# Probabilities times values of a banded attention in fp16 parts, with the two key tiles regrouped

## The diff under test

With u the unmasked transposed probabilities and c the causal mask, `c*u @ V_own + (1-c)*u @ V_prev` is written as `c*u @ (V_own - V_prev) + u @ V_prev`. Each factor is scaled by a power of two and split into a high and a low fp16 part, and of the four products of parts the three without low times low are taken: twelve fp16 products of 256 columns in place of four fp32 ones for each batch. ScalarE takes the high part of u from PSUM, VectorE subtracts it from the scaled u for the low part, and one VectorE multiplication masks both parts. GpSimd forms the difference of the value tiles and the parts of the values. The scale is undone in the products with the gate, which had the constant 0.5. The decode batch keeps its fp32 products.

```diff
+VALUE_BITS = SCORE_BITS + 1
+PROB_BITS = 12
...
-        PTc, PTp = take([2, GRP * P]), take([2, GRP * P])
+        PTc = take([2, GRP * P])
+        PTm, PTu = [x.bitcast(FP16).rearrange("p b (s n) -> p b s n", s=2) for x in (PTc, take([2, GRP * P]))]
...
 # TensorE, batch_pv
-                    for first_, (pt, v) in ((True, (PTc, vg[:, k, :])), (False, (PTp, vg[:, k - 1, :] if k else vmg[:, :]))):
-                        by_half = pt[:, k % 2, :].rearrange("p (u a n) -> p a u n", u=2, a=2)
-                        for a in range(2):
-                            last = mm(B3[HD * a:HD * (a + 1), 0:2 * P].rearrange("p (u n) -> p u n", u=2), v, by_half[:, a],
-                                      start=first_, stop=not first_)
+                    for w, pt in ((1, PTm), (0, PTu)):
+                        for x, y in ((0, 0), (1, 0), (0, 1)):
+                            by_half = pt[:, k % 2, x, :].rearrange("p (u a n) -> p a u n", u=2, a=2)
+                            for a in range(2):
+                                last = mm(B3[HD * a:HD * (a + 1), 0:2 * P].rearrange("p (u n) -> p u n", u=2), vp[:, y, w, k, :],
+                                          by_half[:, a], start=(w == 1 and x + y == 0), stop=(w == 0 and y == 1))
...
 # ScalarE
+            def batch_high(i, k):
+                act.wait_ge(pt_done, NB * i + k + 1)
+                A(PTu[:, k % 2, 0, :], B2[:], ACT.Copy, scale=2.0 ** PROB_BITS).then_inc(pt_high, 1)
...
 # ScalarE, group_step, between the copy of the scores and the exponentials of batch n
+                        if n:
+                            batch_high(i, n - 1)
                         batch_exp(i, n)
...
 # VectorE
+            def value_factors(v):
+
+                for g in (2 * v, 2 * v + 1):
+                    TS(VF[:, 0, g:g + 1].bitcast(I32), unscale(4 + v).bitcast(I32), -1, 0x7F000000 - (VALUE_BITS << 23), ALU.mult, ALU.add)
+                    TS(VF[:, 1, g:g + 1], unscale(4 + v), 0.5 * 2.0 ** (VALUE_BITS - PROB_BITS), None, ALU.mult)
...
 # VectorE, batch_keep
-                    TT(bank4(PTc[:, b, :]), bank4(B2), over(C("causalT"), GRP), ALU.mult)
-                    last = TT(bank4(PTp[:, b, :]), bank4(B2), over(C("prevT"), GRP), ALU.mult)
+                    dve.wait_ge(pt_high, NT * i + k + 1)
+                    STT(out=PTu[:, b, 1, :], in0=B2[:], scalar=2.0 ** PROB_BITS, in1=PTu[:, b, 0, :], op0=ALU.mult,
+                        op1=ALU.subtract).then_inc(o_stat, 1)
+                    dve.wait_ge(o_stat, (NT + 3) * i + k + 1)
+                    both = [x[:, b].rearrange("p s (r n) -> p (s r) n", n=P) for x in (PTm, PTu)]
+                    last = TT(both[0], both[1], over(C("causalT"), 2 * GRP), ALU.mult)
...
 # VectorE, the products with the gate (four places)
-                    STT(out=o, in0=B3[:, 0:2 * P].rearrange("p (u n) -> p u n", u=2), scalar=0.5, in1=o, op0=ALU.mult,
-                        op1=ALU.mult).then_inc(b_gated, 1)
+                    STT(out=o, in0=B3[:, 0:2 * P].rearrange("p (u n) -> p u n", u=2), scalar=VF[:, 1, ds(i, 1)], in1=o,
+                        op0=ALU.mult, op1=ALU.mult).then_inc(b_gated, 1)
...
 # GpSimd, stage
-                G.tensor_copy(vg, Wn[:, :, ds(HD * i, HD)]).then_inc(stage_step, 1)
...
-                G.tensor_copy(vmg, Wm[:, ds(HD * i, HD)]).then_inc(stage_step, 1)
...
+                G.tensor_copy(vfac, VF[:, 0, ds(i, 1)])
...
+                G.tensor_copy(vs[:, 0, :], Wm[:, ds(HD * i, HD)])
...
+                G.tensor_copy(vs[:, 1:NT, :], Wn[:, 0:NT - 1, ds(HD * i, HD)])
...
+                G.tensor_copy(vs[:, NT:2 * NT, :], Wn[:, :, ds(HD * i, HD)]).then_inc(stage_step, 1)
...
+                G.tensor_scalar(vs, vs, vfac, None, ALU.mult).then_inc(stage_step, 1)
...
+                G.tensor_tensor(vs[:, NT:2 * NT, :], vs[:, NT:2 * NT, :], vs[:, 0:NT, :], ALU.subtract).then_inc(stage_step, 1)
...
+                parts_ = [vp[:, x].rearrange("p w k n -> p (w k) n") for x in range(2)]
+                G.tensor_copy(parts_[0], vs).then_inc(stage_step, 1)
...
+                G.tensor_tensor(parts_[1], vs, parts_[0], ALU.subtract).then_inc(stage_step, 1)
```

More of the change, by code:

```diff
@@ L309, in yoco_kernel @@
         kp = take([TOK]).bitcast(FP16).rearrange("p (s n) -> p s n", s=2)
-        vg, vxg, vmg = take([NT, HD]), take([HD]), take([HD])
+        vs = take([2 * NT, HD])
+        vp = take([NT, 2 * HD]).rearrange("p a b -> p (a b)").bitcast(FP16).rearrange("p (s w k n) -> p s w k n", s=2, w=2, k=NT)
+        vxg = take([HD])
+        VF, vfac = take([2, KV]), take([1])
         sm = take([2, 32])
@@ L337, in yoco_kernel @@
         gs_ready, gs_done, gs_step = sem("gs_ready"), sem("gs_done"), sem("gs_step")
-        t_even, t_odd = sem("t_even"), sem("t_odd")
+        t_even, pt_high = sem("t_even"), sem("pt_high")
         t_ready_x, x_hi, glr_step, gate_done = sem("t_ready_x"), sem("x_hi"), sem("glr_step"), sem("gate_done")
@@ L2427, in _ @@
                 elif j > 4:
+                    value_factors(j - 5)
                     v_keep(4 * HEADS, j - 5, Wn, Wx)
@@ L2431, in _ @@
             V.memset(Qz.rearrange("p s n -> p (s n)"), 0.0).then_inc(setup, 1)
+            value_factors(3)
             v_keep(4 * HEADS, 3, Wn, Wx)
@@ L2503, in batch_norm @@
                     x = Pp[:, 0, 0:P]
+                    done = (NT + 3) * i + NT
                     TS(x, x, rinv, None, ALU.mult).then_inc(o_stat, 1)
-                    dve.wait_ge(o_stat, 3 * i + 1)
+                    dve.wait_ge(o_stat, done + 1)
                     TT(Pn.rearrange("p (s u) -> p s u", u=DT), over(Pp[:, 0, 0:DT], DB),
                        C("new_block").rearrange("p (s u) -> p s u", u=DT), ALU.mult).then_inc(o_stat, 1)
-                    dve.wait_ge(o_stat, 3 * i + 2)
+                    dve.wait_ge(o_stat, done + 2)
                     TT(Pp[:, 0, 0:DT], Pp[:, 0, 0:DT], C("old_ok"), ALU.mult).then_inc(o_stat, 1)
-                    dve.wait_ge(o_stat, 3 * i + 3)
+                    dve.wait_ge(o_stat, done + 3)
                     dve.sem_inc(p_scaled, 1)
@@ L2533, in batch_late @@
                 o = O[:, ds(2 * i, 2), COLS[k]]
-                return STT(out=o, in0=early[:, k, :].rearrange("p (u n) -> p u n", u=2), scalar=0.5, in1=o, op0=ALU.mult,
-                           op1=ALU.mult)
+                return STT(out=o, in0=early[:, k, :].rearrange("p (u n) -> p u n", u=2), scalar=VF[:, 1, ds(i, 1)], in1=o,
+                           op0=ALU.mult, op1=ALU.mult)
             def tile_late(i, j):
@@ L2541, in tile_late @@
                 o = tile(O, 2 * i + j)[:, 0:SEQ].rearrange("p (k n) -> p k n", k=NT)
-                return STT(out=o, in0=early[:, :, j * P:(j + 1) * P], scalar=0.5, in1=o, op0=ALU.mult, op1=ALU.mult)
+                return STT(out=o, in0=early[:, :, j * P:(j + 1) * P], scalar=VF[:, 1, ds(i, 1)], in1=o, op0=ALU.mult,
+                           op1=ALU.mult)
             def batch_gate(i, k):
@@ L2983, in stage @@
                 alone(pool)
-                G.tensor_copy(vg, Wn[:, :, ds(HD * i, HD)]).then_inc(stage_step, 1)
-                pool.wait_ge(stage_step, 2 * i + 1)
-                alone(pool)
                 G.tensor_copy(vxg[0:SMP, :], Wx[0:SMP, ds(HD * i, HD)])
                 alone(pool)
-                G.tensor_copy(vmg, Wm[:, ds(HD * i, HD)]).then_inc(stage_step, 1)
-                pool.wait_ge(stage_step, 2 * i + 2)
+                G.tensor_copy(vfac, VF[:, 0, ds(i, 1)])
+                alone(pool)
+                G.tensor_copy(vs[:, 0, :], Wm[:, ds(HD * i, HD)])
+                alone(pool)
+                G.tensor_copy(vs[:, 1:NT, :], Wn[:, 0:NT - 1, ds(HD * i, HD)])
+                alone(pool)
+                G.tensor_copy(vs[:, NT:2 * NT, :], Wn[:, :, ds(HD * i, HD)]).then_inc(stage_step, 1)
+                pool.wait_ge(stage_step, 5 * i + 1)
+                alone(pool)
+                G.tensor_scalar(vs, vs, vfac, None, ALU.mult).then_inc(stage_step, 1)
+                pool.wait_ge(stage_step, 5 * i + 2)
+                alone(pool)
+                G.tensor_tensor(vs[:, NT:2 * NT, :], vs[:, NT:2 * NT, :], vs[:, 0:NT, :], ALU.subtract).then_inc(stage_step, 1)
+                pool.wait_ge(stage_step, 5 * i + 3)
+                alone(pool)
+                parts_ = [vp[:, x].rearrange("p w k n -> p (w k) n") for x in range(2)]
+                G.tensor_copy(parts_[0], vs).then_inc(stage_step, 1)
+                pool.wait_ge(stage_step, 5 * i + 4)
+                alone(pool)
+                G.tensor_tensor(parts_[1], vs, parts_[0], ALU.subtract).then_inc(stage_step, 1)
+                pool.wait_ge(stage_step, 5 * i + 5)
                 src = tile(kdup, i)[:, SEQ:SEQ + SMP].rearrange("p (s b t) -> p b s t", b=2, t=DT)
```

## The program it belongs to

```python
def swa_banded(q, k, v, sinks):
    ...
    kc, vc = with_prev(kb), with_prev(vb)      # the tile before, then the own tile
    ...
    mask = window_mask(qpos, kpos)             # (kpos >= 0) & (kpos <= qpos) & (qpos - kpos < WINDOW)
    s = jnp.einsum('bnqhgd,bnkhd->bnhgqk', qb, kc).astype(jnp.float32) * (HEAD_DIM ** -0.5)
    s = jnp.where(mask[None, :, None, None], s, NEG_INF)
    p = sink_softmax(s, sinks).astype(v.dtype)
    o = jnp.einsum('bnhgqk,bnkhd->bnqhgd', p, vc)
```

## Baseline

| what | value |
|---|---|
| median of 3 runs | 1760.16 us (1758.58 to 1762.39) |
| profiled execution, its own time | 1758.94 us |
| its span in the profile | 1757.3 us |
| TensorE (PE) busy | 1709.8 us, 97% |
| VectorE (DVE) busy | 1090.9 us, 62% |
| ScalarE (ACT) busy | 897.2 us, 51% |
| GpSimd (POOL) busy | 219.7 us, 13% |
| mean granted TensorE clock | 0.991 of full speed |

### Its profile

The page is one execution under the profiler, slowest core; times in us unless marked ns, Lnnn a source line. Parts: engine busy times, 40 slices in busy tenths (PEclk is TensorE's granted clock), DMA queues, the critical chain, the costliest instruction groups (busy, mean ns, idle before and its releaser), DMA issues.

```text
span 1757.3 us, 36436 instructions
## 1 busy us (share of the span) xinstructions
PE 1709.8 (97%) x14217; PEld 1334.2 (76%) x14217; DVE 1090.9 (62%) x2499; ACT 897.2 (51%) x1369; POOL 219.7 (13%) x305
## 2 busy tenths in 40 slices
PE   6999999999999999999999999999999999999996
PEld 4888876787677867786677777787777877778885
DVE  7634846585558556875766874666766667673433
ACT  7545642564345445543345664655665556564442
POOL 1410010111011101101106102011001100011111
PEclk8999999999999999999999999999999999999998
DMA  9523323552265316652545433233233332234432
GB/s 312 151 79 97 85 55 93 165 175 79 61 186 180 83 45 187 199 158 55 165 135 182 165 110 103 83 85 84 72 84 84 84 84 73 77 112 123 115 92 102
DMA packets 270549, 204.56 MB, mean 116 GB/s; under 512 B 8116, under 2 KB 254080, under 8 KB 269136
## 3 DMA queue, kind: packets, MB, share of 16 engines
q1 hardware_dynamic: 251200, 131.78, 27.0%
q0 software_dynamic: 19232, 71.13, 12.0%
HBM read 168.11 MB, written 38.80 MB: 118 GB/s over the span
## 4 chain that ended last, share of the span: by engine, by line
PE 91%; DVE 5%; issue 2%; ACT 1%; DMA 0%; POOL 0%; SPq 0%; POOLq 0%; DVEq 0%; ACTq 0%
PE PP L621 61%; PE PP L879 8%; PE PP L650 3%; PE BS L524 2%; PE B L1072 2%; PE BS L783 2%; PE B L754 2%; PE BS L718 1%; PE B L524 1%; PE BS L1031 1%; PE PP L1165 1%; DVE W L1882 1%; PE B L805 1%; PE BS L781 1%; DVE O L1887 1%
## 5 line engine op out<-in xcount | busy, mean ns | idle before, releaser
L621 PE MATMUL PP<-H,W 128*128 128x280 f16 (+1 forms) x8640 | 1052.4, 281 | 0.7 <-ACT AR L1593 0.7
L621 PEld LDWEIGHTS PP<-H,W 128*128 128x128 f16 x8640 | 833.6, 98 | 185.2 <-issue 20.0
L1251 ACT ACTIVATE W<-W,SCL 128x1024 f16<-128x1024 f32 x240 | 262.6, 1138 | 271.3 <-DVE SCL L1813 229.9
L1882 DVE SCALAR_TENSOR_TENSOR W<-W,SCL 128x1024 f16<-128x1024 f32 x240 | 309.5, 1299 | 120.0 <-ACT W L1251 115.8
L1240 ACT ACTIVATE wjunk<-W 128x2048 bf16<-128x2048 f32 x120 | 227.8, 1898 | 21.2 <-DMA W<-in_w_in_a 9.5
L879 PE MATMUL PP<-O,W 128*128 128x280 f16 x1536 | 189.3, 283 | 0.9 <-DVE O L1887 0.7
L879 PEld LDWEIGHTS PP<-O,W 128*128 128x128 f16 x1536 | 147.5, 98 | 40.8 <-issue 7.1
L1641 ACT ACTIVATE AR<-AR,QF 128x128 f32<-128x128 f32 x128 | 61.6, 482 | 59.7 <-DVE AR L2489 59.7
L2081 DVE SCALAR_TENSOR_TENSOR AR<-AR,B 128x512 f32<-128x512 f32 x32 | 23.9, 747 | 76.7 <-PE B L754 51.2
L621 PE MATMUL PP<-O,W 128*128 128x280 f16 x576 | 69.7, 282 | 0.5 <-DVE AR L2401 0.5
L1386 ACT COPY AR<-BS 128x512 f32<-128x512 f32 (+1 forms) x20 | 11.7, 585 | 110.2 <-PE BS L783 89.1
(11 more groups left out here) (362 smaller groups left out, 1918.5 us busy)
## 6 DMA issues: line engine op xcount, KB each, us to landing
W<-in_w_in_a SPq DMA_DIRECT2D x48, 1024.0 KB, 6.0
W<-in_w_in_b SPq DMA_DIRECT2D x32, 1024.0 KB, 6.0
out<-AR POOLq DMA_DIRECT2D x36, 512.0 KB, 4.3
AR<-in_state_gla POOLq DMA_DIRECT2D x32, 512.0 KB, 5.9
W<-in_w_out_b SPq DMA_DIRECT2D x16, 1024.0 KB, 5.9
W<-in_w_out_a SPq DMA_DIRECT2D x16, 512.0 KB, 5.4
W<-in_w_out_a SPq DMA_DIRECT2D x32, 256.0 KB, 3.9
W<-in_w_kv SPq DMA_DIRECT2D x8, 1024.0 KB, 6.0
```

Source lines behind the costliest of these rows:

```text
L621: last = mm(PP[j % 2][:, c, 0:cols], w[:, k, :], x[:, c * cols:(c + 1) * cols], start=s_, stop=e)
L1251: A(w_parts(j % 2)[0][:, ks], W[:, j % 2, ks], ACT.Copy, scale=SCL[:, j % 4, 0:1]).then_inc(w_hi, 1)
L1882: STT(out=low[:, ks], in0=W[:, j % 2, ks], scalar=SCL[:, j % 4, 0:1], in1=high[:, ks], op0=ALU.mult, op1=ALU.subtract).then_inc(w_ready, 1)
```

## A guess before measuring

TensorE was taken to bound the attention stage, with the serial softmax chain's slack deciding: seven groups give 7 us, the last about 3, so 1760 + 10 = 1770, shaded to 1769 us, range 1755 to 1778.

## On the chip

Change in run time: +0.84%.

The changed kernel takes 1775.01 us (median; 1773.83 to 1775.10) against 1759.87 us for the kernel before in the same runs: a ratio of 1.0084, 95% interval 1.0071 to 1.0096. It is slower by 15 us. The profiled execution spans 1773.2 us against 1757.3.

A forecast was written before the change was run, and what follows sets the result against it.

The forecast's parts named there:

- TensorE's saving: On TensorE, twelve fp16 products replacing eight fp32 passes save some 0.3 us a batch, about 10 us over eight groups.
- The guess from the score products: On TensorE, twelve fp16 values products should take about what twelve fp16 score products take, 0.83 us.
- the shorter fill: On TensorE, shorter fill of the fp16 products was counted into the saving of some 0.3 us a batch.
- The mask step: On VectorE, one subtraction, a wait and one 1024-element product replace two masked products: 0.7 us more per batch.
- The first wait: At the third tile's transposes, 0.6 us of slack meets two longer tiles, 1.4 us: TensorE about 0.9 us late.
- exponentials mostly wait for VectorE anyway: On ScalarE, the added copy waits for the transposes and precedes the next exponentials, which mostly wait for VectorE; no separate size.
- The size: In the attention stage, each group becomes about 1 us longer, giving 7 us over seven groups.
- A chain behind the fourth tile: Tile four's fp32 transposes, the copy, exponentials and mask form a similar chain, leaving a group about 1 us longer.
- The last group: The last attention group, already bound by the softmax chain, adds about 3 us.
- The other side: In the softmax chain, slack absorbs VectorE's added time, TensorE's saving stands: about 1751 us; faster was given 0.18.

## Afterwards

### Why the prediction was right: two longer steps in a serial chain cost more than TensorE saved

**The main cause.** The twelve fp16 products do save time on TensorE, but the change makes the softmax chain through VectorE and ScalarE longer than its slack, and TensorE waits for it. With both added steps taken off (the mask on half the elements, no copy of the high part) the kernel took 1755.91 us, 3 us less than before (1758.92 on that chip); with the full mask alone put back 1767.18, with the copy alone 1764.96; both are the changed kernel, which by its ratio of 1.0084 is 1773.7 on that chip (worked out, not run there). So the wider mask costs 9 us (1764.96 to 1773.7) to 11 (1755.91 to 1767.18), the copy 7 to 9, and everything else of the change gains 3. One group alone says the same: the full mask adds 1.24 to 1.35 us to it, the copy 1.02 to 1.13. GpSimd's longer staging shows no cost: with its scaling, difference and low parts left out the kernel took 1774.00. The forecast had this mechanism and the direction; its size, 9 us, was short of the 15 measured, for the reasons below.

**TensorE's saving: said 0.3 us a batch, is 0.23.** From the start of the values product (probabilities times values; L1072 before, L1079 after) to that of the transposes behind it (L524, L530) took 1.01 us before (1362.49 to 1363.50) and takes 0.78 where nothing waits:

```profile
1377.93 0.85 PE L1079 MATMUL B<-AR 128*64 128x256 f16 x12
...
1378.71 0.66 PE L530 MATMUL B<-CST,AR 128*128 128x128 f32 x4
```

That is 7 us over 32 batches. The guess from the score products (0.83 us for twelve) was good; the four fp32 products had already taken only 1.08 us. No row shows the shorter fill by which the difference of 0.25 was raised to 0.3.

**The mask step: said 0.7 us longer for each batch, is 0.66.** From the start of VectorE's first step on the transposed probabilities to the start of the copy behind the second: 1.20 us before (1360.27 to 1361.47), 1.86 after (1367.45 to 1369.31, shown below).

```profile
1360.27 0.68 DVE L2519 TENSOR_TENSOR AR<-B,CST 128x512 f32<-128x512 f32 x1
...
1361.47 0.41 DVE L2528 COPY AR<-B 128x256 f32<-128x256 f32 x1
```

The masked product of 1024 fp16 elements takes 1.23 us and one of 512, in the kernel with half the mask, 0.69, as long as one of 512 fp32 elements before (0.68): fp16 did not make it quicker here, with a mask that stays fp32. The Trainium skill, "VectorE: DVE Perf Modes", section "What auto-detection actually checks", says that a two-tensor operation is quickened only where every tensor is 16 bits wide; the trace agrees with that, but no run here has a 16-bit mask.

**The first wait: said 0.9 us late at the third tile's transposes, which need the scaled probabilities, is 0.90.** Before, they started 19.58 us after the second tile's scores (1343.92 to 1363.50), after, 20.48 (1350.41 to 1370.89). The timeline after the change shows how:

```profile
1367.45 0.69 DVE L2542 SCALAR_TENSOR_TENSOR AR<-B,AR 128x512 f16<-128x512 f32 x1
1368.17 1.23 DVE L2546 TENSOR_TENSOR AR<-AR,CST 128x1024 f16<-128x1024 f16 x1
...
1369.31 0.42 DVE L2554 COPY AR<-B 128x256 f32<-128x256 f32 x1
...
1369.88 0.85 PE L1079 MATMUL B<-AR 128*64 128x256 f16 x12 [1.08 <-DVE AR L2554]
```

The mask's product ends at 1369.40, the copy of bank B3 can only follow it, and TensorE idles 1.08 us until that copy frees the bank; the scaling comes behind both, and the transposes go when it is ready, at 1370.89. The saving on TensorE could not help here. The forecast put 1.4 us of longer mask steps on two tiles against 0.6 us of slack, which is 0.8 and was written as 0.9. By the rows the two steps are 1.32 us longer, and the slack was 0.46: the transposes started 1.30 us after the scaling before (1362.20 to 1363.50) and start 0.84 after it where they wait for it (1370.05 to 1370.89). That leaves 0.86, so the mechanism held; the hit to two digits is luck, as both terms were too large.

**The copy: "exponentials mostly wait for VectorE anyway" was too light.** ScalarE's copy of the high part stands ahead of the next batch's exponentials. On the prompt tiles the forecast's words held, just: the copy ahead of the third tile's exponentials ended at 1363.01 us and VectorE's last step before them at 1363.03, a tie. (With the mask on half the elements VectorE is earlier, and there the copy holds them by 0.4 us.) On the decode batch they did not hold. Its exponentials (L1641 before, L1648 after) waited for VectorE before the change and started 1.26 us ahead of the fourth tile's transposes (1312.98, 1314.24); after it they start 1.18 us behind them (1378.71, 1379.89). With the copy left out and the full mask they start 0.16 us behind, so 1.02 us of this shift is the copy and its wait. First a row before, then the rows after:

```profile
1312.98 0.40 ACT L1641 ACTIVATE AR<-AR 128x128 f32<-128x128 f32 x1 [2.19 <-DVE AR L2489]
...
1379.40 0.60 ACT L1655 ACTIVATE AR<-B 128x512 f16<-128x512 f32 x1 [3.90 <-PE B L530]
1379.89 0.39 ACT L1648 ACTIVATE AR<-AR 128x128 f32<-128x128 f32 x1
...
1380.37 2.17 ACT L1258 ACTIVATE W<-W,SCL 128x1024 f16<-128x1024 f32 x2
1381.54 1.28 DVE L1895 SCALAR_TENSOR_TENSOR W<-W,SCL 128x1024 f16<-128x1024 f32 x1 [1.91 <-ACT W L1258]
...
1385.22 0.85 PE L1079 MATMUL B<-AR 128*64 128x256 f16 x12 [0.30 <-DVE O L2575]
...
1387.54 0.29 DVE L2548 COPY AR<-B 128x128 f32<-128x128 f32 x1
...
1388.73 0.47 DVE L2575 SCALAR_TENSOR_TENSOR O<-B,AR,O 128x256 f32 x1
1389.12 0.70 DVE L2460 SCALAR_TENSOR_TENSOR AR<-PP,AR 128x544 f16<-128x544 f32 x1
...
1389.97 0.16 PE L557 MATMUL PP<-WSUM,ones 128*128 128x1 bf16 x1 [0.49 <-DVE AR L2460]
```

Fixed order passes the delay on: ScalarE idles 3.90 us for the transposes, copies (L1655), and only then come the exponentials and the weight parts (L1258); VectorE idles 1.91 us for those, masks late, multiplies with the gate late (L2575), and TensorE waits 0.30 us at tile four.

**The size: said 1 us a group, is 1.67.** From the first values product of a group to that of the next took 57.35 us before and takes 59.02. A chain behind the fourth tile was forecast to leave the group about 1 us longer, and at the decode batch's transposes TensorE is 1.07 us behind (from the first tile's values product 24.29 us, 1297.11 to 1321.40, before, and 25.36, 1360.94 to 1386.30, after). What was missed is a third meeting, at L557 in the rows above: VectorE, late with all this, also frees late (L2460) the projection bank into which TensorE sums the next weight block. From those transposes to that sum it took 3.06 us before (1321.40 to 1324.46) and takes 3.67 after (1386.30 to 1389.97): 0.61 us more, and 7 groups of it are 4.3 of the 6 us by which the forecast of 1769 was too low. VectorE had idled there before the change, as a later group of the old trace shows:

```profile
1436.57 0.29 DVE L2522 COPY AR<-B 128x128 f32<-128x128 f32 x1 [1.87 <-PE B L524]
...
1437.65 0.41 DVE L2548 SCALAR_TENSOR_TENSOR O<-B,O 128x256 f32 x1
1437.98 0.70 DVE L2439 SCALAR_TENSOR_TENSOR AR<-PP,AR 128x544 f16<-128x544 f32 x1
...
1439.15 0.17 PE L551 MATMUL PP<-WSUM,ones 128*128 128x1 bf16 x1
```

It waited 1.87 us for TensorE and still freed the bank (L2439, done at 1438.68) before TensorE came (1439.15, after its weights at 1439.04). The change used up that idle time: VectorE's copy of the decode batch's transposed probabilities (L2522 before, L2548 after) starts with no wait. A part of the 0.61 us is neither mask nor copy: from the start of that copy to the start of the step that frees the bank VectorE took 1.41 us before (1436.57 to 1437.98) and takes 1.58 (1387.54 to 1389.12). Between the two lie products with the gate, whose factor was a constant and is now read from a table on chip; 256 columns take 0.47 us (L2575) against 0.41 (L2548 of the old kernel). The forecast has no term for these 0.17 us, and no run takes them off alone.

**The last group: said 3 us, is 3.2.** From its first values product to the clock-keeping products it takes 2.49 us more, 0.79 of them at the lower clock (below), and its first values product waits 0.88 us for VectorE where it waited 0.20; 1.25 us more come behind it, 1.04 of them in the clock-keeping products.

**The other side**, that the chain's slack takes up the added steps and the time ends near 1751 us, needs a chain as short as before. Even so, with both added steps taken off, it was 1755.91: one of the four savings of a group is lost at the transposes of the third tile, which wait for the scaling, and the last group, bound by the chain, gains nothing.

### What to carry to other kernels

Where a serial chain through other engines runs beside a busy TensorE, work that moves from TensorE into that chain is priced by the chain's slack at each place where the two meet, not by busy shares: here VectorE, busy 38 of the 57 us of a group, still had only 0.5 us of slack for 1.3 us of added work. Follow the delay round the whole period to the point where an engine idled before, since that idle time is the slack, and look at each resource that the late engine frees on its way. A step put ahead of others in an engine's fixed order must be priced by what stands behind it, with its own wait: a copy takes 0.60 us, and of the four in a group the last, waiting for the transposes, starts the decode batch's exponentials 1.02 us later. No run here puts that copy behind those exponentials; what this would give back is open.

### What the runs showed of the hardware

TensorE's granted clock falls in the last group, where TensorE keeps waiting. The stretches at its end after the change:

```profile
core 0: us, PE busy (x) PEld busy (x) DVE busy (x) ACT busy (x) POOL busy (x), PEclk, DMA share, GB/s
...
1555.00:1557.00 2.00, 1.25 (x14) 0.76 (x14) 1.64 (x8) 0.27 (x1) 0.00 (x0) 1.00 0.21 60
1557.00:1559.00 2.00, 1.40 (x11) 1.17 (x12) 1.96 (x5) 0.72 (x2) 0.00 (x0) 0.70 0.95 274
1559.00:1562.00 3.00, 1.39 (x12) 1.30 (x12) 1.87 (x10) 1.07 (x4) 0.51 (x1) 0.50 0.45 127
1562.00:1568.00 6.00, 6.00 (x29) 4.24 (x30) 5.55 (x13) 5.32 (x8) 1.67 (x4) 0.50 0.59 195
```

The granted clock falls to 0.50, the 1.2 GHz level, after TensorE waited several times for VectorE; before the change it was still 1.00 up to 1547 us and 0.66 over the next 5 us, in the clock-keeping products. The sixteen products of the last decode batch take 1.89 us there and 1.10 in the other groups, and the 26 clock-keeping products 5.71 us against 4.67 before. With GpSimd's staging shortened and the same waits these two took 1.26 and 4.97, so this part of the loss varies from one execution to another.

GpSimd's copies can stretch beside VectorE. The copy of 256 columns took 1.47 us where it ran beside VectorE's weight split, which reads two on-chip tensors, and the same copy 0.40 before the change (1443.76 us), with VectorE on short steps on PSUM:

```profile
1395.39 1.28 DVE L1895 SCALAR_TENSOR_TENSOR W<-W,SCL 128x1024 f16<-128x1024 f32 x1
1395.46 1.47 POOL L3019 COPY AR<-AR 128x256 f32 x1
```

The Trainium skill, "GPSIMD Engine Reference", section "Specifications", says that GpSimd shares its on-chip memory interfaces with VectorE and contends with VectorE's operations on two on-chip inputs. The trace agrees: the copy ends at 1396.93, just behind the split at 1396.67. The old kernel had the like: its copy of 64 columns took 1.31 us beside that split (1444.61) and takes 0.24 without it (1394.98 after the change). It held nothing up: the staging after the change ends at 1402.42, 17.5 us ahead of the values product that needs it (1419.96).
